# Folding the old state into u after the triangular inverse instead of before it, in a chunked gated-delta stage

**Profile.** How to read it: one execution, slowest core, us unless ns; L and a number is a source line. 1 busy time by engine, 2 the same in 40 slices (tenths; PEclk the granted TensorE clock), 3 DMA queues, 4 the chain that set the end, 5 groups by cost and what they waited for, 6 DMA issues and landing times. The chain is left out here.

```text
span 2370.8 us, 47763 instructions
## 1 busy us (share of the span) xinstructions
PE 2289.0 (97%) x18824; PEld 2033.8 (86%) x18824; DVE 1621.7 (68%) x2754; ACT 1081.2 (46%) x1979; POOL 49.0 (2%) x108
## 2 busy tenths in 40 slices
PE   7999999999999999999969999899999999999998
PEld 7999999987879888888858875577999999997776
DVE  7766766657885486666546797657676766765886
ACT  7322222234563677566745565435522222223453
POOL 0000000000000100000010000010000000000000
PEclk9999999999999999999979999999999999999999
DMA  5343333365463222122138878723143343436454
GB/s 160 103 144 109 117 121 98 118 215 190 131 199 96 63 61 76 54 59 62 48 130 292 263 244 314 244 101 125 44 156 120 100 135 102 133 126 231 141 165 153
DMA packets 292275, 328.41 MB, mean 139 GB/s; under 512 B 18810, under 2 KB 200058, under 8 KB 292113
## 3 DMA queue, kind: packets, MB, share of 16 engines
q1 hardware_dynamic: 292112, 326.16, 42.7%
HBM read 254.63 MB, written 71.47 MB: 138 GB/s over the span
## 5 line engine op out<-in xcount | busy, mean ns | idle before, releaser
L1227 PE MATMUL a_q<-a_uh,a_p_hi 128*128 128x352 f32 x672 | 236.4, 352 | 0.0
L1229 PE MATMUL a_q<-a_uh,a_p_lo 128*128 128x352 f32 x672 | 216.3, 322 | 0.0
L1228 PE MATMUL a_q<-a_ul,a_p_hi 128*128 128x352 f32 x672 | 215.9, 321 | 0.0
L1227 PEld LDWEIGHTS a_q<-a_uh,a_p_hi 128*128 128x128 f32 x672 | 126.6, 188 | 21.3 <-issue 18.8
L1228 PEld LDWEIGHTS a_q<-a_ul,a_p_hi 128*128 128x128 f32 x672 | 127.1, 189 | 0.1
L1229 PEld LDWEIGHTS a_q<-a_uh,a_p_lo 128*128 128x128 f32 x672 | 126.1, 188 | 0.0
L884 PE MATMUL c_q<-c_b_hi,c_a_hi 128*128 128x512 f32 x264 | 104.7, 397 | 2.4 <-DVE c_b_lo L785 1.3
L884 PE MATMUL a_q<-a_b_hi,a_a_hi 128*128 128x512 f32 x264 | 103.6, 392 | 2.1 <-DVE a_a_lo L783 1.9
L885 PE MATMUL c_q<-c_b_hi,c_a_lo 128*128 128x512 f32 x264 | 104.1, 394 | 0.0
L886 PE MATMUL c_q<-c_b_lo,c_a_hi 128*128 128x512 f32 x264 | 103.8, 393 | 0.0
L886 PE MATMUL a_q<-a_b_lo,a_a_hi 128*128 128x512 f32 x264 | 102.8, 389 | 0.0
(11 more groups left out here) (736 smaller groups left out, 7742.7 us busy)
## 6 DMA issues: line engine op xcount, KB each, us to landing
b_page<-in_cache_k SPq DMA_DIRECT2D x128, 256.0 KB, 4.1
b_page<-in_cache_v SPq DMA_DIRECT2D x128, 256.0 KB, 4.2
a_w_raw<-in_ffn_gu SPq DMA_DIRECT2D x44, 512.0 KB, 5.2
c_w_raw<-in_ffn_gu SPq DMA_DIRECT2D x44, 512.0 KB, 5.0
a_a_raw<-hid_rows SPq DMA_DIRECT2D x66, 256.0 KB, 2.7
c_a_raw<-hid_rows SPq DMA_DIRECT2D x66, 256.0 KB, 2.7
a_p_raw<-in_w_in SPq DMA_DIRECT2D x28, 512.0 KB, 4.1
a_raw_d<-in_ffn_d SPq DMA_DIRECT2D x11, 1024.0 KB, 5.2
```

What stands on the lines that cost most here:

```text
L1227: nc.tensor.matmul(self.pm[at % 2][:, 0:TB], wh, self.uh[t][:, c], start=(c == 0), stop=False)
L1228: nc.tensor.matmul(self.pm[at % 2][:, 0:TB], wh, self.ul[t][:, c], start=False, stop=False)
L1229: mm = nc.tensor.matmul(self.pm[at % 2][:, 0:TB], wl, self.uh[t][:, c], start=False, stop=(c == KC - 1))
```

**Timings so far.**

| | before |
|---|---|
| median of 3 runs | 2377.14 us (2372.82 to 2377.34) |
| the profiled execution | 2372.82 us, span 2370.8 us |
| PE busy in the span | 2289.0 us, 97% |
| DVE busy | 1621.7 us, 68% |
| ACT busy | 1081.2 us, 46% |
| POOL busy | 49.0 us, 2% |
| DMA | 328.41 MB, mean 139 GB/s |

**Reference program.**

```python
def gated_delta_rule(q, k, v, g, beta, s0):
    # S_t = a_t S_{t-1} (I - b_t k_t k_t^T) + b_t k_t v_t^T, o_t = S_t^T q_t, chunked WY form
    G = jnp.cumsum(gc, axis=-1)
    decay = jnp.exp(jnp.where(incl, G[..., :, None] - G[..., None, :], -jnp.inf))
    kb = kc * bc[..., None]
    m = jnp.where(strict, jnp.einsum('nbhtk,nbhsk->nbhts', kb, kc) * decay, 0.0)
    rhs = jnp.concatenate([vc * bc[..., None], kb * jnp.exp(G)[..., None]], axis=-1)
    sol = lax.linalg.triangular_solve(m + jnp.eye(C), rhs, left_side=True, lower=True, unit_diagonal=True)
    u_base, w_state = sol[..., :dv], sol[..., dv:]
    qk = jnp.einsum('nbhtk,nbhsk->nbhts', qc, kc) * decay
    def step(s, inp):
        u = u_i - w_i @ s
        o = (q_i * jnp.exp(g_i)[..., None]) @ s + qk_i @ u
        s = s * jnp.exp(g_last) + (k_i * jnp.exp(g_last - g_i)[..., None]).T @ u
        return s, o
```

**Modification.** In each chunk u was X (v - exp(G) (k S)), scaled by beta: one product group with the old state, one step of DVE, one product group with X. Now W = (X applied to exp(G) k) is made first, without the state, is negated on its way out of PSUM by ACT (`nwt`), and u is accumulated in one PSUM bank from X v and nwt S. Keys scaled by exp(G) (`kg`) are made by ACT, and their factor `rkg` by DVE. `rest`, `neg_eg` and the second buffer of `kn_t` go. The waits for `kd_ready` and `at_ready` move to other product groups. All constants of the order of issue are different, among them those of the gate sums on PE: -43.46 before, -13.81 now, where the key rounds begin at -16.12 and -16.38.

```diff
--- before.py
+++ after.py
@@ -2262,7 +2262,7 @@
 SMALL = 5
 EARLY_ROWS = 2
 EARLY_TILES = NT - 1
-FACTORS = "rq rqg rk rkb rkbg rkd beta eg".split()
+FACTORS = "rq rqg rk rkb rkg rkbg rkd beta eg".split()
 
 
 MASK_STEPS = 3 * SMALL + 14
@@ -2313,16 +2313,16 @@
     pool.wait_ge(made, count)
 
 
-CHUNK_AT = (0.0, 13.02, 24.39, 37.7, 49.66, 62.92, 75.2, 87.24)
-KEY_AT = (-16.12, 1.821, 10, 1.461)
-VALUE_AT = (41.05, 1.723, 17, 2.126)
-NORM_AT = (-17.37, -10.66)
-WEIGH_AT = (0.0, 4.03)
-PE_AT = {"invert": (0.15, 1.33, 3.63, 3.99, 5.68, 6.54, 7.4, 3.16, 8.54, 8.81, 11.04, -8.81), "advance": (8.78, 13.13, 15.62, 17.51), "gates": (-43.46,), "prepare": (-11.29, -9.32, -8.2, -6.08, -3.83, -1.65), "scores": (2.45,), "turn_keys": (0.27, -12.67), "values": (0.05, 1.58, -30.63)}
-ACT_AT = {"chain": (0.39, 3.41, 5.61, 7.0, 8.66, 10.05, -15.22), "advance": (4.41, 13.94), "gates": (-30.77, -41.18), "norms": (1.8, 3.3), "prepare": (-11.03, -9.42, -6.95, -35.25, -4.14, -2.8), "key_copies": (-0.12, 0.18), "weigh": (4.28, 11.47, 19.75), "weights": (0.21, -27.8), "head_norms": (24.61, 27.8)}
-DVE_AT = {"chain": (1.78, 4.08, 6.31, 7.59, -3.32, 9.05, -26.25, 10.9), "advance": (8.78, 15.6, 19.33), "gates": (-45.59, -26.31, -16.57), "norms": (2.18, 4.76), "prepare": (-10.62, -20.88, -5.18, -3.84, -1.84, -27.46), "key_copies": (0.33, -3.45), "logits": (2.42,), "weigh": (6.1, 13.38, 19.37, -26.87), "keep": (2.15,), "finish": (26.05, 30.08, 22.45, 25.02)}
-POOL_AT = {"levels": (-57.98,)}
-SP_AT = {"pages": (0.74, 7.19), "chunk_rows": (-95.52, -10.93, 3.62, 10.18, 4.04), "attended": (8.41,), "head_gates": (13.73, 26.39), "first_rows": (5.4,)}
+CHUNK_AT = (0.0, 12.78, 24.01, 37.28, 50.14, 62.92, 75.86, 88.68)
+KEY_AT = (-16.38, 1.831, 10, 1.474)
+VALUE_AT = (39.99, 1.784, 17, 2.054)
+NORM_AT = (-16.66, -7.93)
+WEIGH_AT = (0.0, 7.17)
+PE_AT = {"invert": (1.33, 2.48, 3.06, 4.08, 5.36, 1.12, 6.71, 7.87, 9.16, 9.78, 10.67, 10.87), "advance": (12.21, 13.57, 15.56, 17.72), "gates": (-13.81,), "prepare": (-13.0, -8.96, -7.58, -5.66, -3.76, -2.57), "scores": (2.21,), "turn_keys": (-0.15, 0.05), "values": (-0.59, 1.85, -22.26)}
+ACT_AT = {"chain": (1.57, 3.06, 4.6, 6.61, 8.77, 10.64, -7.8), "advance": (3.75, 11.47, 11.97, 14.67), "gates": (-32.66, -13.79), "norms": (0.21, 2.68), "prepare": (-12.98, -8.98, -7.14, -25.02, -4.8, -2.4), "key_copies": (-0.44, -21.13), "weigh": (1.22, 9.24, 13.75), "weights": (0.29, 13.23), "head_norms": (19.37, 24.8)}
+DVE_AT = {"chain": (2.73, 4.31, 5.27, 7.79, 9.36, 0.77, -9.27, 10.57), "advance": (16.14, 17.82), "gates": (-23.72, -15.1, -26.49), "norms": (1.52, 4.86), "prepare": (-10.42, -11.54, -5.33, -3.72, -2.4, 0.05), "key_copies": (0.11, -10.41), "logits": (2.51,), "weigh": (6.11, 12.05, 15.41, -0.79), "keep": (2.23,), "finish": (22.88, 26.14, 27.61, 8.83)}
+POOL_AT = {"levels": (-5.88,)}
+SP_AT = {"pages": (0.41, 1.33), "chunk_rows": (-51.23, -20.71, -4.62, 11.18, 1.56), "attended": (-3.14,), "head_gates": (3.95, 17.43), "first_rows": (-1.07,)}
 
 
 def paced(at, n):
@@ -2376,11 +2376,9 @@
         dec = s.sb("dec", [P, H, P])[:]
         mt = [s.sb(f"mt{z}", [P, H, P]) for z in range(2)]
         squares = sc[:].rearrange("p z h c -> p (z h c)")
-        kn_t = [s.sb(f"kn_t{z}", [P, H, P]) for z in range(2)]
-        qn_t = s.sb("qn_t", [P, H, P])
+        kn_t, qn_t = s.sb("kn_t", [P, H, P]), s.sb("qn_t", [P, H, P])
         qe_t = [s.sb(f"qe_t{z}", [P, H, P]) for z in range(2)]
-        kd = s.sb("kd", [P, H, P])
-        neg_eg = s.sb("neg_eg", [P, NT, 4])
+        kg, kd = s.sb("kg", [P, H, P]), s.sb("kd", [P, H, P])
         at = [s.sb(f"at{z}", [P, H, P]) for z in range(2)]
         mask_in, one_in = s.sb("mask_in", [P, SMALL, R]), s.sb("one_in", [P, R])
         mt_in = s.sb("mt_in", [P, H, R])
@@ -2393,7 +2391,7 @@
         mean_h, root_h, newton_h = (s.sb(n, [P, H_DN + H_SB]) for n in ("mean_h", "root_h", "newton_h"))
         x_half = s.sb("x_half", [2 * R, H, 2 * R])
         inverse = [s.sb(f"inverse{z}", [P, H, P]) for z in range(2)]
-        rest, u = s.sb("rest", [P, H, P]), s.sb("u", [P, H, P])
+        nwt, u = s.sb("nwt", [P, H, P]), s.sb("u", [P, H, P])
         state = [s.sb(f"state{z}", [P, H, P]) for z in range(2)]
 
         S0, S1, S2, S3, S4, D0, D1, D3 = (s.ps(n, [P, H, P]) for n in "S0 S1 S2 S3 S4 D0 D1 D3".split())
@@ -2598,12 +2596,12 @@
                     yield begin(i) + PE_AT["prepare"][4]
                     pe.wait_ge(E("held"), i + 1)
                     for h in range(H):
-                        mm = nc.tensor.matmul(D1[:, h], kn_t[i % 2][:, h], kn_t[i % 2][:, h], start=True, stop=True)
+                        mm = nc.tensor.matmul(D1[:, h], kn_t[:, h], kn_t[:, h], start=True, stop=True)
                     mm.then_inc(E("gram_mm"), 1)
                     yield begin(i) + PE_AT["prepare"][5]
                     pe.wait_ge(E("m_ready"), i + 1)
                     for h in range(H):
-                        mm = nc.tensor.matmul(D1[:, h], kn_t[i % 2][:, h], qn_t[:, h], start=True, stop=True)
+                        mm = nc.tensor.matmul(D1[:, h], kn_t[:, h], qn_t[:, h], start=True, stop=True)
                     mm.then_inc(E("qk_mm"), 1)
 
             def invert():
@@ -2664,30 +2662,31 @@
                 for i in range(NT):
                     X, old = inverse[i % 2], state[i % 2]
                     yield begin(i) + PE_AT["advance"][0]
-                    pe.wait_ge(E("turned"), 3 * i + 2)
+                    pe.wait_ge(E("inverted"), i + 1)
+                    pe.wait_ge(E("kg_ready"), i + 1)
+                    pe.wait_ge(E("at_ready"), i + 1)
+                    at_least(pe, E("o_out"), i)
+                    for h in range(H):
+                        mm = nc.tensor.matmul(D3[:, h], kg[:, h], X[:, h], start=True, stop=True)
+                    mm.then_inc(E("w_mm"), 1)
+                    yield begin(i) + PE_AT["advance"][1]
+                    pe.wait_ge(E("nwt"), i + 1)
                     if i == 0:
                         pe.wait_ge(E("zeros_made"), 1)
                     else:
                         pe.wait_ge(E("state_done"), i)
-                    at_least(pe, E("o_out"), i)
                     for h in range(H):
-                        mm = nc.tensor.matmul(D3[:, h], kn_t[i % 2][:, h], old[:, h], start=True, stop=True)
-                    mm.then_inc(E("seen_mm"), 1)
-                    yield begin(i) + PE_AT["advance"][1]
-                    pe.wait_ge(E("inverted"), i + 1)
-                    pe.wait_ge(E("rest"), i + 1)
-                    pe.wait_ge(E("kd_ready"), i + 1)
-                    for h in range(H):
-                        mm = nc.tensor.matmul(D3[:, h], X[:, h], rest[:, h], start=True, stop=True)
+                        nc.tensor.matmul(D3[:, h], X[:, h], rows[i % 3][:, 2 * DN + h * P:2 * DN + (h + 1) * P], start=True, stop=False)
+                        mm = nc.tensor.matmul(D3[:, h], nwt[:, h], old[:, h], start=False, stop=True)
                     mm.then_inc(E("u_mm"), 1)
                     yield begin(i) + PE_AT["advance"][2]
                     pe.wait_ge(E("u_out"), i + 1)
+                    pe.wait_ge(E("kd_ready"), i + 1)
                     for h in range(H):
                         mm = nc.tensor.matmul(D3[:, h], kd[:, h], u[:, h], start=True, stop=True)
                     mm.then_inc(E("ds_mm"), 1)
                     yield begin(i) + PE_AT["advance"][3]
                     pe.wait_ge(E("state_done"), i + 1)
-                    pe.wait_ge(E("at_ready"), i + 1)
                     for h in range(H):
                         nc.tensor.matmul(D3[:, h], qe_t[i % 2][:, h], old[:, h], start=True, stop=False)
                         mm = nc.tensor.matmul(D3[:, h], at[i % 2][:, h], u[:, h], start=False, stop=True)
@@ -2804,12 +2803,10 @@
 
             def prepare():
                 for i in range(NT):
-                    for n, to in enumerate((qn_t, kn_t[i % 2], qe_t[i % 2])):
+                    for n, to in enumerate((qn_t, kn_t, qe_t[i % 2])):
                         yield begin(i) + ACT_AT["prepare"][n]
                         act.wait_ge(E("turn_mm"), 3 * i + n + 1)
-                        if n == 1:
-                            at_least(act, E("seen_mm"), i - 1)
-                        elif n == 2:
+                        if n == 2:
                             at_least(act, E("o_mm"), i - 1)
                         nc.scalar.activation(to[:], D1[:], ACT.Copy).then_inc(E("turned"), 1)
                     yield begin(i) + ACT_AT["prepare"][3]
@@ -2852,13 +2849,17 @@
 
             def advance():
                 for i in range(NT):
-                    yield begin(i) + ACT_AT["advance"][0]
-                    act.wait_ge(E("factors"), i + 1)
-                    at_least(act, E("ds_mm"), i)
-                    for h in range(H):
-                        step = nc.scalar.activation(kd[:, h], rows[i % 3][:, DN + h * P:DN + (h + 1) * P], ACT.Copy, scale=fac["rkd"][:, i, h:h + 1])
```

(27 more changed lines are left out.)

**Predicted.** The prediction took PE, nearly always occupied, to bound the chunk stage of some 290 us. It summed +8.9 (product group), +1 (copy waits) and -5 (filled wait) to about +5 us: 2382 us, range 2370 to 2393.

**Effect.** The edit cost 0.85% of the run time.

The changed kernel takes 2394.79 us in the median of four runs, against 2376.26 us before, also of four: ratio 1.0085, 95% interval 1.0064 to 1.0105. The forecast was 2382 us, so it had the right side and about a quarter of the size.

The account below looks back on a forecast made before the run.

Parts of the forecast that it names:

- the added group counts in full: Interleaved chunk stage: one more product group per chunk on PE, which has hardly any slack, about +8.9 us.
- The second key scaling and the negating copies: ACT in the chunk stage: a second key scaling (10.1 us by the existing one) and eight negating copies fit its load.
- PE waits 1 or 2 us more for copies: PE between its products in the chunk stage: may wait 1 or 2 us more for ACT's copies; counted as +1.
- the sum: Whole kernel: +8.9 for the group, +1 for copy waits, -5 for the filled wait, about +5 us.
- The path from state to state: Each chunk: shorter by a product group and the DVE step, but doesn't set the chunk's some 27 us; no term.
- the wait of 6.8 us: PE's wait for the gate sums at the stage's start: two rounds of key transposes fill most of it, about -5 us.
- The rest of the new order of issue: Inversion: no term; only the faster case had order and lighter DVE remove most of PE's 4.5 and 4.1 us copy waits.

**Why the change cost 18.5 us, and the forecast said 5.**

The changed kernel took 2394.79 us against 2376.26 us. **The main cause has two halves of about the same size: one product group more for PE in each chunk (1.0035 to 1.0037 when it was added alone), and the new dependencies, which took the new algebra to 1.0074 in the old order and to 1.0085 in its own. In the old order, what the dependencies cost is a product that could be made early and had filled a wait inside the triangular inversion. In the changed kernel itself, how the second half divides among its waits stays open.**

- *PE has hardly any slack, so the added group counts in full.* Right. With one product group of the old algebra simply made twice in each chunk, 64 instructions more, the kernel took 1.0037 times as long, about 9 us (6 to 12 by its interval); the forecast had 8.9.
- *The second key scaling and the negating copies fit into ACT's idle time, and PE waits 1 or 2 us more for copies.* Right as far as ACT's load goes. With these products and a like load of ACT on top, the kernel took 1.0035 times as long, and PE waited for ACT's copies in the inversion no longer than before (9.1 against 9.0 us): the load was free. In the changed kernel these waits are 2.3 us longer, where the sum had 1 us; that has another reason than the load.
- *The path from state to state gets shorter, and that doesn't matter.* This is the step that failed. It looked only at how long the path is, not at when its pieces can be made, and so put the new dependencies at nothing. In the old algebra the product of keys and old state needs nothing of the inverse, so it could stand between two products of the inversion, p5 and b5, while ACT copied the result of p5 for b5: b5 waited 0.4 us in all for that copy. In the new algebra every product of `advance` that leads to u needs the finished inverse (`kg` times X, X times v) or comes behind one that does (`nwt` times state), and nothing of them can go into that gap. The new algebra in the old order of issue had b5 wait 5.4 us and took 1.0074 times as long. With a product group of no use put into the gap, 64 instructions more, b5 waited 0.4 us, PE's idle time in the stage fell from 26.9 to 20.9 us, and the kernel took no longer (1.0069). With the kernel before changed only in that its early product, and the step of DVE on it, came behind the inversion, b5 waited 5.3 us, PE was idle for 29.2 instead of 22.0 us, and the kernel took 1.0035 times as long; 3.1 us of that idle time stood in front of the product with X, which that run also made late. That the added group and the early product come to 0.72% together (0.37% + 0.35%), close to the 0.74% of the new algebra in the old order, is thus in part chance.
- *In the changed kernel's own order* the gap itself is mostly closed: key products, value products or products of the next chunk stand in it in five of the eight chunks, and b5 waits 1.9 us. The loss shows at other places: PE's last product of the inversion waits 5.8 us for ACT's copy instead of 4.5, `kg` times X waits 2.3 us for the last step of the inverse, and at the start there is the wait of 2.15 us told below. That those are the places from which the work in the gap was taken is likely, but no run shows it.
- *What the waits cost by themselves was the sum.* It was not. In the changed kernel the granted clock fell to 0.50 behind a stretch in which PE was busy for 0.72 of 2 us, and a group of value products took 1.93 instead of 1.07 us. Over the stage the mean clock was 0.96 instead of 0.98, an estimated 6 us of PE time that no wait shows. How much of the loss goes by the clock and how much by idle time differed from kernel to kernel: with the early product moved the clock didn't fall more often, and the stage grew by idle time alone; with the gap filled in the new algebra it rose from 0.96 to 0.97. What decides between the two stays open.
- *The key rounds ahead of the gate sums fill the wait of 6.8 us, -5 us.* Wrong. PE then waited for the first page instead, as the timeline of the changed kernel shows:

```profile
1237.11 6.14 PE L2706 MATMUL b_S<-w_ident,b_page 128*128 128x128 f32 x32 [7.45 <-DMA b_page<-in_cache_k]
1248.10 2.82 PE L2706 MATMUL b_S<-w_ident,b_page 128*128 128x128 f32 x16 [2.15 <-DVE w_w_early L3090]
```

  The first keys are turned 8.6 us after PE's first instruction of the part (1228.5 us), where it was 9.8 us before: 1.2 us won. The second wait, 2.15 us, is for a copy that stands on DVE behind the steps that follow the gate sums, and the group of key turns after it takes 2.82 us instead of the usual 2.06, at the lower clock. With the old start put back in the changed kernel, it took 1.0061 times as long as before instead of 1.0085. The intervals overlap, so a cost of the new start isn't shown, but a gain of 5 us is ruled out.
- *The rest of the new order of issue is neutral.* In effect yes: the new algebra took 1.0074 in the old order and 1.0085 in its own, inside each other's intervals. That isn't because order doesn't matter. The old algebra in the new order took 1.0088; there its early product stood ahead of p5 and so no longer filled the gap, and b5 waited 1.9 us.

The range, 2370 to 2393 us, ended just under the measured time because what the new dependencies cost, in idle time and by the clock, had no place in the sum.

**What to carry to other kernels.**

When an algebraic change moves products on an engine that is full on average, ask of each product what it has to wait for, not only how long it takes: one that depends on little can fill the gaps of a chain of steps that wait for each other. Here 64 instructions, 8 x 1.1 us, cost about 9 us behind the chain and nothing measurable in the gap. Before a wait is counted as won, look for the one just behind it; here PE could begin the gate sums 8.0 us after its first instruction of the part in the kernel before, and the first page came after 8.6 us in the changed one. And an order of issue belongs to its dependencies: the old algebra lost 0.9% by the other's order. The new algebra gained nothing measurable by its own, which doesn't show that no better order for it exists. The product that filled the gap without use, queries times old state, is one that the output of the chunk needs anyway; whether it can be made there in earnest wasn't tried.

**What the runs showed of the hardware.**

Waits and falls of the clock go together only loosely. In the changed kernel three of the four falls in the stage came with or up to 3 us behind a wait of PE of 1.5 to 2.2 us; ahead of the fourth, at 1471 us, PE had waited for 0.42 us. The waits of 1.23 and 1.32 us at 1349 and 1354 us were followed by none. Where a fall follows, it can cost more than the wait: the one at 1416 us, with a wait of 1.70 us, took an estimated 3.4 us, by the mean clocks of 0.56, 0.50, 0.50 and 0.73 in the four stretches of 2 us from 1416 us on. Nor does the sum of idle time set the clock. It was 0.96 with 26.2 us idle in the changed kernel, 0.99 with 29.2 us idle where the early product had been moved, and 0.97 with 20.9 us idle where a product of no use filled the gap. 12.7 us more of ACT work, in a stage in which ACT's copies are what PE waits for most often, cost nothing measurable (1.0035 with it, 1.0037 without).
